# Elementwise work moved from GpSimd to VectorE in a two-layer decoder, with later evictions, spread loads and ten difference buffers

## The edit

The scale of the norm (`LNG`) moves from GpSimd, right after ScalarE, to VectorE, right before the bias, which is on VectorE in every phase. The gate product in `proj_stream` goes to VectorE, reads PSUM itself, and the copy `ZC` is gone. Beside attention the evictions of an output block are issued after the next block's matmuls (except the fourth block's). The buffers `Ab` go from six to ten. The two loads of `MIDG` are issued after the gate projection's first and second block of head 15, into other addresses; the scratch and the norm's vectors move too. The last four `WOB` loads are issued one a unit.

```diff
+                    prev, self.ev = self.ev, (t, nb, bank)
+                    if prev:
+                        self.evac(*prev)
+                    if not self.defer or nb == 3:
+                        self.evac(*self.ev)
+                        self.ev = None
...
+            def evac(self, t, nb, bank):
...
+                kb.op("dve", lambda: V.scalar_tensor_tensor(out=seg, in0=seg, scalar=ALPHA, in1=PS[bank][:, :],
+                                                            op0=ALU.mult, op1=ALU.add),
+                      R=[sk, ("ps", bank)], W=[sk])
+                kb.op("dve", lambda: V.bn_stats(out=STATS[p][:, nb * 6:(nb + 1) * 6], in_=seg),
...
-                    kb.op("pool", lambda: G.tensor_tensor(out=seg, in0=seg, in1=self.LNG[:, hs], op=ALU.mult),
-                          R=keys + [self.tag + "LNG"], W=keys)
...
-                be, bo = ("pool", G) if self.pool_add else ("dve", V)
-                kb.op(be, lambda: bo.tensor_tensor(out=seg, in0=seg, in1=self.LNB[:, hs], op=ALU.add),
+                kb.op("dve", lambda: V.tensor_tensor(out=seg, in0=seg, in1=self.LNG[:, hs], op=ALU.mult),
+                      R=keys + [self.tag + "LNG"], W=keys)
+                kb.op("dve", lambda: V.tensor_tensor(out=seg, in0=seg, in1=self.LNB[:, hs], op=ALU.add),
...
-        ZC = [mv(108 * K + 2 * K * i, 512, F32, ("ZC", i)) for i in range(2)]
...
-        NU, NP, NA, NAT = 3, 5, 6, 3
+        NU, NP, NA, NAT = 3, 5, 10, 3
...
-                        kb.op("act", lambda: A_.copy(out=ZC[zc], in_=PS[bank][:, :]), R=[("ps", bank)], W=[("ZC", zc)])
...
-                        kb.op("pool", lambda: G.tensor_tensor(out=SZ[zs], in0=SZ[zs], in1=ZC[zc], op=ALU.mult),
-                              R=[("ZC", zc), ("SZ", zs)], W=[("SZ", zs)])
+                        kb.op("dve", lambda: V.tensor_tensor(out=SZ[zs], in0=SZ[zs], in1=PS[bank][:, :], op=ALU.mult),
+                              R=[("ps", bank), ("SZ", zs)], W=[("SZ", zs)])
                     yield None
+                    if kind == "Z" and h == NH_B - 1 and tb < 2:
+                        pre_load(tb)
...
-        MIDG = [mv((32 + 16 * i) * K, KC * 512).rearrange("p (c n) -> p c n", c=KC) for i in range(2)]
+        MIDG = [mv(16 * i * K, KC * 512).rearrange("p (c n) -> p c n", c=KC) for i in range(2)]
...
-                      [(16 * K, 20 * K), (24 * K, 28 * K), (128 * K, 136 * K)], 0, [4, 5], lambda t: [("y", t, 0), ("y", t, 1)], False)
+                      [(48 * K, 52 * K), (56 * K, 60 * K), (128 * K, 136 * K)], 32 * K, [4, 5], lambda t: [("y", t, 0), ("y", t, 1)], False)
...
-                    if pos == 1:
-                        for i in range(12, 16):
-                            ld_wob(i)
-                    if pos == 3:
-                        pre_load(1)
                     if pos == 0:
-                        pre_load(0)
                         opB.load_ln()
                         opB.ldx(0)
                         lastph[0] = True
+                    if 1 <= pos <= 4:
+                        ld_wob(11 + pos)
```

More of the change, by code:

```diff
@@ L290, in __init__ @@
                 self.maxx = NT
-                self.pool_add = False
+                self.defer = False
+                self.ev = None
                 self.q = "sp"
@@ L343, in tile @@
                 yield None
+            def evac(self, t, nb, bank):
+                p = t % 2
+                sk = (self.tag + "SC", t % self.ns, nb)
+                seg = self.scr[t % self.ns][nb // 2][:, (nb % 2) * 512:(nb % 2 + 1) * 512]
+                kb.op("dve", lambda: V.scalar_tensor_tensor(out=seg, in0=seg, scalar=ALPHA, in1=PS[bank][:, :],
+                                                            op0=ALU.mult, op1=ALU.add),
+                      R=[sk, ("ps", bank)], W=[sk])
+                kb.op("dve", lambda: V.bn_stats(out=STATS[p][:, nb * 6:(nb + 1) * 6], in_=seg),
+                      R=[sk], W=[("STATS", p)])
             def norm(self, t):
@@ L360, in norm @@
                           R=keys + [lk], W=keys)
-                for hf, (seg, keys) in enumerate(segs):
-                    hs = slice(hf * 1024, (hf + 1) * 1024)
-                    kb.op("pool", lambda: G.tensor_tensor(out=seg, in0=seg, in1=self.LNG[:, hs], op=ALU.mult),
-                          R=keys + [self.tag + "LNG"], W=keys)
                 self.fin = [(t, 0), (t, 1)]
@@ L824, in build @@
         SZ = [mv(80 * K + 2 * K * i, 512, F32, ("SZ", i)) for i in range(NSZ)]
-        ZC = [mv(108 * K + 2 * K * i, 512, F32, ("ZC", i)) for i in range(2)]
         al = Bump(176 * K, 205 * K + 640)
-        NU, NP, NA, NAT = 3, 5, 6, 3
+        NU, NP, NA, NAT = 3, 5, 10, 3
         U = [al(514, F32, ("Ub", i)) for i in range(NU)]
         P = [al(514, F32, ("Pb", i)) for i in range(NP)]
-        A = [al(512, BF16, ("Ab", i)) for i in range(NA)]
+        A = [al(512, BF16, ("Ab", i)) for i in range(6)]
+        A += [mv((106 + i) * K, 512, BF16, ("Ab", 6 + i)) for i in range(4)]
         ATL = [(al.p + 31) // 32 * 32, 160 * K, 164 * K]
@@ L892, in proj_stream @@
                         zs = (h * 4 + tb) % NSZ
-                        zc = tb % 2
-                        kb.op("act", lambda: A_.copy(out=ZC[zc], in_=PS[bank][:, :]), R=[("ps", bank)], W=[("ZC", zc)])
                         kb.op("act", lambda: A_.activation(out=SZ[zs], in_=PS[bank][:, :], func=AF.Sigmoid),
                               R=[("ps", bank)], W=[("SZ", zs)])
-                        kb.op("pool", lambda: G.tensor_tensor(out=SZ[zs], in0=SZ[zs], in1=ZC[zc], op=ALU.mult),
-                              R=[("ZC", zc), ("SZ", zs)], W=[("SZ", zs)])
+                        kb.op("dve", lambda: V.tensor_tensor(out=SZ[zs], in0=SZ[zs], in1=PS[bank][:, :], op=ALU.mult),
+                              R=[("ps", bank), ("SZ", zs)], W=[("SZ", zs)])
                     yield None
+                    if kind == "Z" and h == NH_B - 1 and tb < 2:
+                        pre_load(tb)
                     if kind == "Z" and tb == 3:
@@ L1036, in av @@
                     group_done(gq)
-        MIDG = [mv((32 + 16 * i) * K, KC * 512).rearrange("p (c n) -> p c n", c=KC) for i in range(2)]
+        MIDG = [mv(16 * i * K, KC * 512).rearrange("p (c n) -> p c n", c=KC) for i in range(2)]
         for i in range(2):
-            kb.reg(("MIDG", i), (32 + 16 * i) * K, 15 * K)
-            kb.reg(("MIDX", i), (47 + 16 * i) * K, K)
+            kb.reg(("MIDG", i), 16 * i * K, 15 * K)
+            kb.reg(("MIDX", i), (15 + 16 * i) * K, K)
         gst = {"done": -1, "loaded": 1, "used": -1}
@@ L1076, in build @@
         for k in range(NUN + 2):
-            opB.pool_add = True
+            opB.defer = True
             opB.q = "pool"
@@ L1145, in build @@
         opB.banks = [4, 5, 0, 1, 2, 6]
-        opB.pool_add = False
+        opB.defer = False
         opB.q = "sp"
```

## What the kernel has to compute

```python
# layer A: chunkwise mLSTM, 8 heads (key 128, value 256); layer B: stick-breaking attention, 16 heads of 128
# S = D = 2048, ALPHA = (2.0 * 2) ** 0.25
u = x @ w_in                       # q,k | v | o | z | gates
h = mlstm(silu(conv(q)), silu(conv(k)), v, i, f)          # per head, normed
h = sigmoid(o) * h * silu(z)
x = layernorm(ALPHA * x + h @ w_out, ln_g, ln_b)

k, v = split(x @ kv_w)             # shared keys and values
q, z = split(x @ b_w_in)
# A[t,s] = sigmoid(z_ts) * prod_{s<j<t} (1 - sigmoid(z_tj)), s < t
att = A @ v
y = layernorm(ALPHA * x + (att * silu(z)) @ b_w_out, ln_g, ln_b)
```

## The kernel as it stood

| what | value |
|---|---|
| median of 3 runs | 2820.5 us (2805.0 to 3012.55) |
| profiled execution | 2803.52 us, span of the core shown 2802.2 us |
| busy in the span | TensorE 93%, VectorE 68%, ScalarE 39%, GpSimd 16% |
| chain that ended last | TensorE 77%, VectorE 8%, issue 6%, DMA 5% |
| 2300 to 2400 us (attention) | TensorE 96.51 us, VectorE 92.04 us busy, clock 1.00 |
| scan (line 972), whole kernel | 640 of 1181 ns |
| difference (line 980), whole kernel | 640 of 605 ns |
| VectorE product out of PSUM (line 1031) in 1700 to 2440 us | 39, 26.6 us busy |
| gate product on GpSimd (line 897) in 1700 to 2440 us | 38 of 1684 ns |
| scans (line 972) in 1700 to 2440 us | 391, idle before them 77.1 us |
| VectorE evictions (line 328) in 2440 to 2610 us | waited 2.9 and 1.2 us for TensorE |

### Profiler output for the unedited kernel

The page is one execution under the profiler, slowest core; times in us unless marked ns, Lnnn a source line. Parts: engine busy times, 40 slices in busy tenths (PEclk is TensorE's granted clock), DMA queues, the critical chain, the costliest instruction groups (busy, mean ns, idle before and its releaser), DMA issues.

```text
span 2802.2 us, 48242 instructions; the slowest of 8 cores (2779.5 to 2802.2 us)
## 1 busy us (share of the span) xinstructions
PE 2604.2 (93%) x13562; PEld 1281.4 (46%) x13827; DVE 1905.3 (68%) x3212; ACT 1105.6 (39%) x2363; POOL 435.5 (16%) x440
## 2 busy tenths in 40 slices
PE   6799999999999999999998999999999999955997
PEld 2455555555555654444443443444444444422443
DVE  3545555555555445662897998899898898878666
ACT  1344444444444542332443444444444444433111
POOL 1000010000000113331110111111111101013333
PEclk9999999999999999999999999999999999977998
DMA  9702134141204228874667665666666666471463
GB/s 138 134 11 54 25 71 74 35 85 25 54 11 85 43 72 230 223 211 98 100 101 97 108 113 100 106 112 97 109 113 112 107 104 106 80 203 62 136 183 120
DMA packets 416210, 283.57 MB, mean 101 GB/s; under 512 B 356176, under 2 KB 380624, under 8 KB 411344
## 3 DMA queue, kind: packets, MB, share of 16 engines
q1 hardware_dynamic: 395792, 180.26, 29.8%
q0 software_dynamic: 20160, 100.21, 21.0%
HBM read 239.00 MB, written 50.07 MB: 103 GB/s over the span
## 4 chain that ended last, share of the span: by engine, by line
PE 77%; DVE 8%; issue 6%; DMA 5%; ACT 3%; SPq 1%; POOL 0%; DVEq 0%; ACTq 0%; another core or an unknown queue 0%; POOLq 0%
PE PS L872 29%; PE PS L322 14%; PE PS L583 11%; PE PS L468 7%; PE PS L600 5%; PE PS L950 4%; PE PS L1022 4%; DMA M<-M 3%; DVE M L487 3%; DVE M L972 1%; ACT M L479 1%; DVE M L484 1%; DMA M<-a_qk 1%; SPq L133 1%; PE PT L683 1%
## 5 line engine op out<-in xcount | busy, mean ns | idle before, releaser
L872 PE MATMUL PS<-M 128*128 128x512 bf16 x3994 | 967.9, 380 | 39.9 <-PE PS L950 6.4
L972 DVE TENSOR_TENSOR_SCAN M<-M 128x513 f32<-128x513 f32 (+3 forms) x640 | 752.4, 1181 | 182.3 <-ACT M L953 171.1
L872 PEld LDWEIGHTS PS<-M 128*128 128x128 bf16 x4096 | 381.2, 97 | 548.9 <-issue 163.5
L953 ACT ACTIVATE M<-PS 128x512 f32<-128x512 f32 (+3 forms) x640 | 337.9, 534 | 450.8 <-PE PS L950 274.7
L583 PE MATMUL PS<-M 128*128 128x512 bf16 x1969 | 475.7, 381 | 14.1 <-ACT M L603 9.4
L322 PE MATMUL PS<-M 128*128 128x512 bf16 x2005 | 451.0, 382 | 14.7 <-DVE M L1031 6.5
L980 DVE TENSOR_TENSOR M<-M 128x512 bf16<-128x512 f32 (+3 forms) x640 | 374.4, 605 | 17.7 <-DMA M<-M 17.7
L322 PEld LDWEIGHTS PS<-M 128*128 128x128 bf16 x2048 | 199.9, 98 | 256.1 <-issue 25.6
L583 PEld LDWEIGHTS PS<-M 128*128 128x128 bf16 x2048 | 189.3, 98 | 216.8 <-issue 17.3
L468 PE MATMUL PS<-M 128*128 128x512 bf16 x989 | 241.5, 388 | 29.5 <-DMA M<-a_qk 16.2
L266 POOL TENSOR_TENSOR M<-M 128x1 f32<-128x1 f32 x160 | 87.8, 549 | 1130.9 <-DVE M L667 862.7
(11 more groups left out here) (119 smaller groups left out, 1982.1 us busy)
## 6 DMA issues: line engine op xcount, KB each, us to landing
M<-b_wp POOLq DMA_DIRECT2D x64, 512.0 KB, 6.1
y<-M SPq DMA_DIRECT2D x59, 512.0 KB, 3.4
M<-a_g POOLq DMA_DIRECT2D x8, 2048.0 KB, 17.6
M<-x SPq DMA_DIRECT2D x32, 512.0 KB, 5.4
M<-y SPq DMA_DIRECT2D x22, 512.0 KB, 5.6
M<-M SPq DMA_TRANSPOSE x680, 2.5
M<-xT POOLq DMA_DIRECT2D x8, 1024.0 KB, 11.5
M<-a_qk POOLq DMA_DIRECT2D x16, 512.0 KB, 8.6
```

What stands on the lines that cost most here:

```text
L872: kb.op("pe", lambda: P_.matmul(PS[bank][:, :], lhsT=WR[w][:, c, :], rhs=XTv[:, tb, c, :], start=(c == 0), stop=(c == KC - 1)), R=[("WR", ...
L953: kb.op("act", lambda: A_.activation(out=U[us][:, 512 - w:512], in_=PS[zb][:, 0:w], func=AF.Sigmoid, scale=-scale), R=[("ps", zb)], W=[("U ...
L972: kb.op("dve", lambda: V.tensor_tensor_scan(out=rev(P[ps], 512 - w, 513), data0=rev(U[us], 512 - w, 513), data1=d1, initial=init, op0=ALU. ...
```

## Measured

The kernel now needs 0.52% less time.

The changed kernel takes 2793.33 us (median of 15 runs) against 2808.63 us for the kernel before: ratio 0.9948, 95% interval 0.9931 to 0.9965, so about 14.6 us less. The profiled execution took 2793.3 us.

What follows compares the result with a forecast made beforehand. TensorE was taken to hold the kernel nearly everywhere except the last head, where it waits for VectorE's differences. 12 + 15 + 4 + 1 + 8 - 16 - 5, about 19 us below 2805 to 2820, gave 2791 us, range 2768 to 2816.

Steps and rivals of the forecast that it cites:

- The steady attention stretch: Heads 0 to 15: gate products add four 0.68 us VectorE operations per 76 us head, mostly fitting its idle time; 5 us charged.
- The wait at the start of the last head: Last head's start: ten buffers and spread loads take away most of a 17.5 us wait for a transpose DMA, about 12 us.
- Stretching in the last head: Last head: without GpSimd's operations scans and differences shorten, some 15 us saved; output tiles' added VectorE operations cost 16 us.
- Later evictions: Last head: deferred evictions save up to 4 us of VectorE's waits for TensorE.
- Clock: Last head: a fuller TensorE keeps a better clock for part of it, worth 8 us.
- The end: Final chain: two GpSimd multiplies exchanged for two shorter VectorE ones, about 1 us saved.
- The way to the other side: Each head: early loads and VectorE filled to 96% make TensorE wait 2 us a head, 30 us, giving 2830 us.
- The part about the early loads: Head 14: two early middle loads, 2 MB each, fall where transposes still go by DMA; part of the 2830 us case.
- 23 us of the sum: Last head: 12 us wait, 15 stretching, 4 evictions and 8 clock saved, less 16 for output tiles' VectorE operations.

## Afterwards

### Why the forecast time was right and most of its sum was not

**What the change did.** The kernel went from 2808.6 to 2793.3 us (ratio 0.9948) because the gate product of heads 0 to 14 left GpSimd. With this product alone moved to VectorE the kernel before took 0.9941 (0.9921 to 0.9962) of its time, and 0.9926 (0.9900 to 0.9951) with ScalarE's copy kept. In both, the stretch from the first score matmul to the last projection matmul fell from 1134.6 us (1126.4 to 1142.4 by core) to 1121.3 and 1121.2 us, the 1121.2 us of the full change. All the rest of the change adds nothing to that by the totals: the full change's 0.9948 lies inside both of these intervals.

**The mechanism.** A scan that is issued while GpSimd multiplies gets nowhere until GpSimd is done. Before, a gate product ran from 1545.95 to 1547.65 us, and the scan issued at 1546.46 took 2.27 us, against 1.27 us for one with GpSimd idle; the mean of 366 full scans between 1400 and 2400 us was 1390 ns, against 1272 to 1274 with the product on VectorE. The Trainium skill, "SBUF — State Buffer", section "Who interferes with whom", says that "A DVE instruction with two SBUF inputs contends with a GpSimd instruction that reads SBUF"; the scan and GpSimd's product are such a pair, and the trace agrees, with 2.27 us against 1.27 in that place. The product itself costs VectorE 0.68 us, so VectorE's total stays about level (888 of 1000 us before, 890 after). What changed is when the differences are ready, and in the end TensorE waits for them at a value matmul. These are its waits of the kernel before in 1400 to 2400 us (for what, us in total, times, longest):

```profile
PE PS L1022 <- DMA M<-M: 14.3, 5, 6.3
...
PE PS L1022 <- DVE M L972: 1.9, 1, 1.9
```

Over the eight cores these waits in heads 0 to 14 are 4.6 to 16.2 us, 10.6 by the median, and 0 to 2.3 us with the change. That is most of the 13.4 us.

The waits do not stand at the gate products. Of the 82.1 us of the eight cores together, 75.8 stand at one place of a head, in heads 2 to 8: 26 to 33 us after the head's last gate product and 7 to 14 us after GpSimd's queue has issued the head's 512 KB load of layer B's output weights (`b_wo`). Of these heads one in which TensorE does not wait lasts 74.9 us, and the two with the longest waits, 6.3 and 6.8 us, last 83.5 and 84.2 us. The longest wait of the core shown (start, us, engine, line; lines between left out):

```profile
1490.38 0.54 POOL L122 DMA_DIRECT2D M<-b_wo  x1
...
1492.13 11.30 SPq L133 DMA_TRANSPOSE M<-M  x4
...
1503.49 0.42 DVE L980 TENSOR_TENSOR M<-M 128x256 bf16<-128x256 f32 x1 [4.38 <-DMA M<-M]
...
1503.64 0.90 PE L1022 MATMUL PS<-M 128*128 128x512 bf16 x2 [6.28 <-DMA M<-M]
```

How the one leads to the other is seen by setting the kernel before beside the one with the gate product alone on VectorE (means over heads 2 to 8 of the eight cores; times count from the weight load that is issued beside the last gate product). Before, a head's first five differences end 1.2 us later. By the seventh VectorE has caught up (0.07 us later), but the queue of the transposes, where issuing one takes about 1.2 us, has not: the sixth to eighth transposes of the head are issued 1.95 us after their differences instead of 1.03. The eighth then lands 9.8 us after its difference instead of 4.8, and that is next to the loads. The load seems to belong to it as much as the delay: with the product on VectorE these waits nearly vanish though the same loads are issued, and heads without this load have almost none. It is not the whole condition, since heads 9 to 11 have the load and no wait there, and a kernel with the load moved instead was not run.

**The steady attention stretch.** The forecast charged 5 us for the gate products in a VectorE 92% busy. This is the step that failed: it applied the stretching by GpSimd to the last head only, and counted the added product without the lengthening that it removes. Measured, the term is a gain of 13.4 us, since most of TensorE's waits for late transposes went away together with the stretched scans.

**The wait at the start of the last head.** The forecast took 12 us off for ten buffers and spread loads. The wait is still there. Before, VectorE waited 11.5 us for a buffer whose transpose was under way, and TensorE 11.9 us for VectorE; now VectorE has buffers, and TensorE waits 16.9 us for the last transposes at the value matmul. The buffers did end VectorE's wait: with six instead of ten in the changed kernel VectorE waited 11.3 to 13.5 us for one on every core, with ten not at all. But TensorE's wait is there with either number, 17.3 to 19.5 us with six and 15.0 to 17.7 with ten. A buffer lets the producer go on, but not the consumer. The last transposes share the DMA engines with the loads at the boundary, and two of these, 1920 KB each, were moved to just before them. With those two put back into the last head the wait was 6.4 us on the slowest core (6.4 to 8.8 over the cores, against 15.0 to 17.7) and the last head 143.7 us instead of 149.0. With six buffers instead of ten the last head took 150.3 and heads 0 to 14 1122.4 us, about 1 us more each.

**Stretching in the last head.** The forecast took 15 us off for stretched scans and differences and charged 16 us for scale and bias on VectorE. Both are right in size: scans fell from 1292 to 1134 ns and differences from 775 to 608 (means over several widths), which is 17.7 us over 54 and 55 of them, and scale and bias took 14.6 us there. They cancel, as forecast.

**Later evictions.** The forecast saved up to 4 us of VectorE's waits. It missed what they do to TensorE: beside attention the output blocks alternate between two banks, and an eviction that comes one block later holds a bank into the time when the next block but one wants it. TensorE waited 16.3 us for them; without the deferral it waited for none, and the last head took 143.4 us instead of 149.0. The term is a loss of about 5.6 us in this stage; in the total it does not stand clear of the noise (ratio to the kernel before 0.9927, interval 0.9899 to 0.9956, against 0.9948).

**Clock.** The forecast gave 8 us for a better clock, without a working for the size. In three windows of 50 us from the start of the last head the granted clock was 0.69, 0.83 and 0.86 before and 0.69, 0.88 and 0.88 after. It is the same where TensorE stands in the long wait at the boundary and a little higher behind it, so the direction was right; the last head as a whole took 147.5 us before and 149.0 after, so no 8 us reached it.

**Layer A.** The forecast had no term for it. The first score matmul comes at 1318.7 to 1322.5 us by the median in the four kernels with the norm's scale on GpSimd, and at 1325.4 to 1328.5 in the four with it on VectorE: a loss of about 7 us between the means, and of 3 to 6 us when the scale of layer A alone is put back on GpSimd. With it put back the total was 0.9941 (0.9919 to 0.9964), which does not settle what this is worth at the end.

**The end.** About 1 us was forecast for the last chain, and it is 1.2 us (17.3 to 16.1).

**The way to the other side.** The forecast saw TensorE waiting more in every head, at 2830 us. It waits less: at most 2.3 us on a core in heads 0 to 14. The part about the early loads was right in kind, but they cost once, at the boundary, about 5.3 us of the last head.

So 2791 us was met by luck, by errors that cancel: 23 us of the sum were put into the last head, which did not get shorter at all, and 5 us were charged where 13.4 came back.

**What stays open in the last head.** With the gate product alone moved, the last head is 7 to 8 us shorter than before (140.2 and 139.3 us by the median). Four gate products of the next head's projections run just before the boundary, and without them VectorE's wait for a buffer there fell from 10.6 us by the median of the cores (8.6 to 13.1) to 4.4 and 3.7 us, and one core of each run kept a longer wait of TensorE for the transposes (21.1 and 11.2 us). The full change does not have this gain: its TensorE waits 15.0 to 17.7 us there on every core. The later evictions and the early loads, at 5.6 and 5.3 us, can account for that, but they were not removed together.

### What to carry to other kernels

Price an operation on GpSimd by what it does to VectorE while it runs, and take that from the form means of VectorE's instructions in each stage where the two overlap, not only in the stage with the large idle times. When a wait on a buffer is to be removed, look for who else waits for the same transfer: with more buffers alone that wait stays, as it did here. Before evictions are put off by a block, count the banks: with two, the matmuls pay.

### What was not expected of the hardware

A scan and a GpSimd multiply do not share, they take turns: a 1.27 us scan issued half a microsecond into a 1.70 us product took 2.27 us, and two scans issued 0.57 us into a 1.77 us one took 3.67 us together. In the last head of the kernel before, single scans of 3.36 us were in the chain that ended last, beside GpSimd's additions of 2.8 us; with all of these products on VectorE the longest of the 640 scans of a core took 1.29 us.

A delay of 1.2 us in VectorE's work outlived VectorE's own recovery, in the queue of the transposes, where each issue takes about 1.2 us. The eighth transpose of a head then landed 9.8 us after its difference instead of 4.8, in heads 2 to 8.
